# A hybrid encoder layer on eight cores: one token block loaded ahead of the query weights, and keys projected ahead of queries

## The chip, the cores and the metric

The kernel runs on 8 cores of one Trainium2 chip. Each core takes one half (2,048 tokens) of one of four sequences; nothing is exchanged between cores. The time is that of the device, in microseconds (us), of the slowest core.

## What is computed

The reference, cut to what matters here:

```python
h = rmsnorm(x, norm1_g)
z = h @ w_in            # q | k | v of 512 columns each, Fourier input, memory q, three gates
qa = rmsnorm(na_q.reshape(B, S, 8, 64), na_q_g)     # queries and keys normed per head of 64
ka = rmsnorm(na_k.reshape(B, S, 8, 64), na_k_g)
y_na = neighbourhood_attention_2d(qa, ka, va, na_rpb) @ w_na_o
mem_kv = rmsnorm(mem, mem_norm_g) @ w_mem_kv        # 256 memory tokens: keys and values
...
x = x + (g0 * y_na + g1 * y_f + g2 * y_mem) @ w_out
x = x + jnp.square(jax.nn.relu(rmsnorm(x, norm2_g) @ w_ff1)) @ w_ff2
```

The change touches the first part alone: norm of the tokens, projection to q, k and v, and the projection of the memory tokens.

## The kernel before

Engines are programmed separately and meet only at semaphores; each runs its own list in the order in which it is written. TensorE multiplies, ScalarE makes squares and reciprocal roots, VectorE scales and copies out of PSUM, GpSimd (POOL) and SyncE issue transfers.

**Blocks.** Tokens come in 17 blocks of 256 (1 MB each, float32). Block 5 is the memory tokens, the others are of x. Three buffers `xb` hold them, so block 3 goes where block 0 was. A block passes four steps: load (`load_block`, SyncE), squares (`token_squares`, ScalarE, L1169), their sum by a product with ones (`token_sums`, TensorE, L710), root (`token_rstd`, ScalarE, L1176 and L1178), and scaling into the bf16 store `HT` (`token_scale`, VectorE, L1443, eight operations, each of which raises the semaphore `v_h` by one). "Block 3 scaled" is `v_h` at 32.

**Items.** The projections are a list `ITEMS` that is walked by all three engines. ("v", t, 0) is the values of 128 tokens (L762); ("k", a, hp) and ("q", a, hp) are 128 columns of keys or queries for tokens 512a to 512a+511 (L767), and need blocks 2a and 2a+1; ("mk", ...) and ("mv", ...) project the memory tokens (L755, L764). An item is 8 matmuls into PSUM bank i mod 5, and waits until the item five places back has been taken out. For keys and queries, ScalarE squares the result (L1185), TensorE sums it per head (L719), ScalarE makes the root (L1193, L1195) and VectorE scales it away (`take`, L1473); values are copied (L1451). `_mixed` takes one of each of its lists in turn. What an item needs of the blocks is one line:

```python
    last = a // 2 if kind == "v" else min(2 * a + 1, 8)
```

**Tables.** `SUMS_AFTER` says after which item the sums, root and scaling of a block come, on every engine (item 8: block 3; item 12: block 4; item 15: block 5). `SQ_AFTER` says after which item ScalarE makes the squares of a block (item 7: block 3). `CAST_AFTER` says after which item a set of weights is turned from float32 to bf16.

**Weights.** The weights of v, k and q (2 MB each, in two halves) are loaded by `load_w(0)`, `load_w(1)`, `load_w(2)` into a staging area and cast by `cast_w`: those of q by two operations of VectorE (L1498, L1501), which raise `v_cw` to 3 and 4. The staging area of q is where the weights of the memory projection (`wkv`, 2,048 KB of bf16 from 4 MB of float32) go later, so GpSimd waits for `v_cw` at 4 before it issues that load (L552). The first item that needs `wkv` is ("mk", 0, 0), item 28.

**SyncE's list** is: constants, block 0, weights of v, block 1, weights of k, block 2, then (after the first cast on both engines, `v_cw` and `a_cw` at 1) the weights of q, then blocks 3, 4, ..., each n of them once block n - 3 has been scaled.

Of the kernel before, what the change touches and what calls it, by code (L numbers as in the profile page):

```python
# [37 lines left out]
def pair_column(i, side):  # L38

    return OCT[side][i // 16][i % 2] + i % 16 // 2  # L40
# [38 lines left out]
NBLK = 17  # L79
# [4 lines left out]
def _mixed(*lists):  # L84

    return [it for its in zip(*lists) for it in its]


def _tb(kind, tb):
    return [(kind, tb, hp) for hp in range(4)]  # L90


def _vt(t0, n=4):
    return [("v", t, 0) for t in range(t0, t0 + n)]


_K1, _Q1, _K2, _Q2, _K3, _Q3 = _tb("k", 1), _tb("q", 1), _tb("k", 2), _tb("q", 2), _tb("k", 3), _tb("q", 3)
ITEMS = (_vt(0) + _tb("k", 0)[:3] + _vt(4, 1) + _tb("k", 0)[3:] + _vt(5, 1) + _tb("q", 0)[:2] + _vt(6, 1) + _tb("q", 0)[2:] + _vt(7, 1)
         + _mixed(_K1, _Q1, _vt(8)) + [("mk", 0, 0), ("mv", 0, 0), ("mk", 0, 2), ("mv", 1, 0)]
         + _mixed(_K2[:2], _Q2[:2], _vt(12, 2)) + _mixed(_K2[2:], _Q2[2:]) + _Q3 + _mixed(_K3[:2], _K3[2:], _vt(14, 2))  # L100
         + [("k", 4, 0), ("k", 4, 2)] + _vt(16, 2))
NORMED = [i for i, it in enumerate(ITEMS) if it[0] in ("k", "q", "mk")]
UNIT = {i: u for u, i in enumerate(NORMED)}
NU1 = len(NORMED)
LAST_MEM = ITEMS.index(("mv", 1, 0))
LAST_Q = ITEMS.index(("q", 3, 3))

# [2 lines left out]

SUMS_AFTER = {0: 1, 4: 2, 8: 3, 12: 4, 15: 5, 19: 6, 22: 7, 25: 8, 28: 9, 31: 10, 34: 11, 37: 12, 40: 13, 43: 14, 46: 15, 49: 16}
SQ_AFTER = {3: 2, 7: 3, 10: 4, **{i: n + 1 for i, n in SUMS_AFTER.items() if 4 <= n < NBLK - 1}}
CAST_AFTER = {1: 1, 7: 2}
WU_AFTER = (34, 41)


def h_block(n):

    return n if n < MEM_BLK else n - 1
# [6 lines left out]

BIAS_AT = len(ITEMS) - 4

# [35 lines left out]
def gate_products(G):  # L164

    return 4 * G if G < 3 else 12 + 7 * (G - 3)
# [15 lines left out]
def build():  # L182
# [30 lines left out]
    with st:  # L213
# [4 lines left out]
        def sem(n):  # L218
            return st.enter_context(nc.semaphore(n))
# [163 lines left out]
        a_sq, p_ss, a_ln, a_rs, v_h = sem("a_sq"), sem("p_ss"), sem("a_ln"), sem("a_rs"), sem("v_h")  # L383
# [66 lines left out]
        def sync_prog(e):  # L450
            def load_w(n):
                wi, stage = WORDER[n]
                e.dma_start(out=wst[stage][0], in_=wqkv_d[wi, 0]).then_inc(d_wa[wi], 16)
                e.dma_start(out=wst[stage][1], in_=wqkv_d[wi, 1]).then_inc(d_wb[wi], 16)

            def load_halves(n):
                e.dma_start(out=xb[n][:, 0:1024], in_=xt_d[n][:, 0:1024]).then_inc(d_xa[n], 16)
                e.dma_start(out=xb[n][:, 1024:2048], in_=xt_d[n][:, 1024:2048]).then_inc(d_x[n], 16)

            def load_block(n):  # L460
                src = memt_d if n == MEM_BLK else xt_d[h_block(n)]
                e.dma_start(out=xb[n % 3], in_=src).then_inc(d_x[n % 3], 16)


            e.dma_start(out=cst[:], in_=cst_d).then_inc(d_cst, 16)
            e.dma_start(out=vec[:], in_=vecs_d).then_inc(d_cst, 16)
            load_halves(0)
            load_w(0)
            load_halves(1)
            load_w(1)  # L470
            load_block(2)
            e.wait_ge(v_cw, 1)
            e.wait_ge(a_cw, 1)
            load_w(2)
            for n in range(3, NBLK):
                e.wait_ge(v_h, 8 * (n - 2))
                load_block(n)
            for i in range(32):
                e.wait_ge(a_x, i + 1)
                for c2 in range(2):  # L480
                    e.dma_start(out=xsc_d[pair_column(i, c2)].rearrange("a j e -> (a j) e"), in_=Xr[i % 4][c2 * 64:(c2 + 1) * 64, :]).then_inc(d_xo[i % 4], 16)
            e.wait_ge(v_pm, 64)
            e.dma_start(out=ftab, in_=tab_d).then_inc(d_tab, 16)
            e.wait_ge(p_o, 64)
            e.dma_start(out=cwf, in_=cwf_d).then_inc(d_cwf, 16)
            for s in range(4):
                e.wait_ge(d_xo[s], 32 * 8)
            e.wait_ge(p_u, 32)
            for a in range(2):
                e.dma_start(out=upper[a * 64:(a + 1) * 64], in_=xsc_d[:, a].rearrange("c (k j) e -> c k (j e)", k=8)).then_inc(d_xt, 16)  # L490
            def load_x(tb):
                for h in range(2):
                    e.dma_start(out=x1[tb][:, :, h * 256:(h + 1) * 256], in_=xt_d[2 * tb + h].rearrange("p (k t) -> p k t", k=8)).then_inc(d_xr[tb], 16)

            def load_x0(lo, hi, done):
                for h in range(2):
                    e.dma_start(out=x1[0][:, lo:hi, h * 256:(h + 1) * 256], in_=xt_d[h].rearrange("p (k t) -> p k t", k=8)[:, lo:hi, :]).then_inc(done, 16)

            e.wait_ge(p_g, gate_products(21))
            load_x0(0, 6, d_xr[0])  # L500
            e.wait_ge(g_ad, 64)
            load_x0(6, 8, d_xr0b)
            e.wait_ge(p_y, 96)
            for tb in range(1, 4):
                load_x(tb)
            for i in range(32):
                tb, d = i // 8, i % 8
                if d % 2 == 1 and i < 30:
                    e.wait_ge(v_f2, 7 * 32 + i + 1)
                    e.dma_start(out=y[tb, :, d - 1:d + 1, :], in_=x1[tb][:, d - 1:d + 1, :]).then_inc(d_y, 16)  # L510
                elif i >= 30:
                    e.wait_ge(v_f2, 7 * 32 + i + 1)
                    e.dma_start(out=y[tb, :, d, :], in_=x1[tb][:, d, :]).then_inc(d_y, 16)
            e.wait_ge(d_y, 17 * 16)


        def gpsimd_prog(e):
# [48 lines left out]
            copy_queries(0, 1)  # L566
            e.wait_ge(p_it, len(ITEMS))
            e.dma_start(out=nabi[1], in_=nabi_d[1]).then_inc(d_nabi[1], 16)
# [129 lines left out]
        def tensor_prog(e):  # L698
# [14 lines left out]
            def head_sums(i):  # L713
# [3 lines left out]
                e.wait_ge(f_sq, u + 1)  # L717
                mat = ones if ITEMS[i][0] == "mk" else blk64
                e.matmul(ps[5 + u % 2][:], lhsT=mat, rhs=hsq[u % 2], start=True, stop=True).then_inc(f_s, 1)  # L719
# [438 lines left out]
        def scalar_prog(e):  # L1158
# [39 lines left out]
            def cast_w(n):  # L1198
                wi, stage = WORDER[n]
                e.wait_ge(d_wb[wi], 16)  # L1200
                e.activation(out=wqkv[wi][:, :, 256:512], in_=wst[stage][1], func=AF.Copy).then_inc(a_cw, 1)
# [20 lines left out]
            for i in range(len(ITEMS)):  # L1222
# [4 lines left out]
                if i in SUMS_AFTER:  # L1227
                    token_rstd(SUMS_AFTER[i])
                if i in CAST_AFTER and CAST_AFTER[i] == 1:
                    cast_w(1)  # L1230
# [205 lines left out]
        def vector_prog(e):  # L1436
# [68 lines left out]
            for i in range(len(ITEMS)):  # L1505
# [4 lines left out]
                if i in SUMS_AFTER:  # L1510
                    token_scale(SUMS_AFTER[i])
                if i in CAST_AFTER:
                    cast_w(CAST_AFTER[i])
                if i in WU_AFTER:
# [418 lines left out]
```

## Time and profile before

| | |
|---|---|
| time, median of 3 runs | 1085.01 us (1084.24 to 1085.65) |
| the profiled execution, its own time | 1083.34 us |
| its span on the slowest core (core 5) | 1081.6 us (the eight: 1079.1 to 1081.6) |
| TensorE busy | 1034.0 us, 96% of the span |
| VectorE, ScalarE, GpSimd busy | 741.6, 560.9, 318.6 us |
| mean granted TensorE clock | 0.994 |

Times in the rows are microseconds from the start of the span of the core. PE is TensorE, ACT is ScalarE, DVE is VectorE, SPq and POOLq are the queues of SyncE and GpSimd. In a timeline a row merges like instructions in a run; the square brackets hold the idle time of the engine before it and who ended it. Since the engines take their lists in order, a late item holds back all that stands behind it.

### The profile page before, as it was taken

What the parts mean: (1) busy time and instruction counts of PE and PEld (TensorE: products, weight loads), DVE (VectorE), ACT (ScalarE), POOL (GpSimd) and SP (SyncE); (2) the same over time, 40 slices, a digit from 0 to 9 for tenths busy, and PEclk for the clock granted to TensorE, in tenths of its full rate; (3) what the DMA queues carried; (4) which work ended last, traced back from release to release, by engine and by line L of the source; (5) the groups of instructions that cost most, each with busy time, mean ns of one, the idle gap of its engine ahead of it and who ended that gap; (6) DMA issues with size and microseconds to landing.
All of it is one profiled execution on the core that took longest, in us unless ns stands there. A gap on an engine that the chain in (4) does not pass through costs nothing.

```text
span 1081.6 us, 19582 instructions; the slowest of 8 cores (1079.1 to 1081.6 us)
## 1 busy us (share of the span) xinstructions
PE 1034.0 (96%) x5502; PEld 503.7 (47%) x5502; DVE 741.6 (69%) x1254; ACT 560.9 (52%) x1028; POOL 318.6 (29%) x407
## 2 busy tenths in 40 slices
PE   3899999999998989999999999999999999999998
PEld 2445456666544543444444444444444444444443
DVE  3577867666666776676766477577777777777777
ACT  3688889999697422333333345334444444444430
POOL 0000154450331286667673200523030404040000
PEclk9999999999999998999999999999999999999999
DMA  8685643553393413040311682204031222222007
GB/s 270 218 218 189 186 81 73 102 104 75 52 234 68 72 20 59 1 79 2 59 21 58 180 171 59 40 2 78 15 64 33 47 40 40 40 40 40 1 13 299
DMA packets 30630, 93.01 MB, mean 86 GB/s; under 512 B 2880, under 2 KB 15296, under 8 KB 24768
## 3 DMA queue, kind: packets, MB, share of 16 engines
q0 software_dynamic: 9376, 40.90, 21.6%
q1 hardware_dynamic: 21152, 50.86, 15.0%
q8 instruction: 50, 0.82, 0.3%
q14 instruction: 52, 0.43, 0.1%
HBM read 117.96 MB, written 12.58 MB: 121 GB/s over the span
## 4 chain that ended last, share of the span: by engine, by line
PE 85%; ACT 6%; issue 4%; DVE 3%; DMA 1%; ACTq 0%; SPq 0%; DVEq 0%
PE ps L1145 20%; PE ps L1074 16%; PE ps L987 12%; PE ps L1038 5%; PE ps L1065 5%; PE ps L801 4%; PE ps L1035 3%; PE ps L1093 3%; PE ps L767 2%; PE ps L826 2%; PE ps L996 2%; PE ps L762 2%; PE ps L839 1%; ACT arena L1274 1%; DMA arena<-w_qkv 1%
## 5 line engine op out<-in xcount | busy, mean ns | idle before, releaser
L1145 PE MATMUL ps<-arena 128*128 128x512 bf16 x1024 | 223.5, 379 | 0.0
L1727 DVE TENSOR_TENSOR arena<-ps,arena 128x512 f32<-128x512 f32 x256 | 173.3, 689 | 44.1 <-DVE arena L1727 29.2
L1074 PE MATMUL ps<-arena 128*128 128x512 bf16 x784 | 171.5, 379 | 0.0
L1145 PEld LDWEIGHTS ps<-arena 128*128 128x128 bf16 x1024 | 100.2, 98 | 120.8
L987 PE MATMUL ps<-arena 128*128 128x512 bf16 x588 | 133.0, 384 | 5.2 <-DVE arena L1626 5.2
L1074 PEld LDWEIGHTS ps<-arena 128*128 128x128 bf16 x784 | 76.7, 98 | 92.5
L1386 ACT ACTIVATE arena<-ps 128x512 f32<-128x512 f32 x28 | 16.7, 597 | 168.0 <-PE ps L1074 168.0
L622 POOL TENSOR_TENSOR arena<-arena 128x512 f32<-128x512 f32 (+1 forms) x64 | 79.2, 1267 | 53.2 <-DVE arena L1651 53.1
L987 PEld LDWEIGHTS ps<-arena 128*128 128x128 bf16 x588 | 57.9, 99 | 76.5 <-issue 8.9
L1651 DVE TENSOR_TENSOR arena<-arena,ps 128x512 f32<-128x512 f32 x96 | 65.4, 685 | 23.2 <-PE ps L1038 12.9
L604 POOL TENSOR_TENSOR arena<-arena 128x512 bf16<-128x512 bf16 x60 | 68.1, 1163 | 27.7 <-PE ps L996 18.4
L1404 ACT ACTIVATE arena<-arena 128x512 bf16<-128x512 f32 x112 | 70.5, 630 | 10.6 <-ACT arena L1399 0.4
L1351 ACT ACTIVATE arena<-ps,vec 128x512 f32<-128x512 f32 x54 | 37.0, 687 | 70.2 <-PE ps L987 52.6
L1274 ACT ACTIVATE arena<-ps 128x512 bf16<-128x512 f32 (+1 forms) x136 | 72.5, 615 | 1.4 <-PE ps L826 1.3
L801 PE MATMUL ps<-arena 128*128 128x512 bf16 x256 | 66.5, 383 | 3.8 <-ACT arena L1285 3.1
L1564 DVE TENSOR_TENSOR arena<-arena 128x1024 bf16<-128x1024 bf16 (+2 forms) x64 | 45.8, 716 | 34.3 <-ACT arena L1274 17.2
L1443 DVE SCALAR_TENSOR_TENSOR arena<-arena,vec 128x256 bf16<-128x256 f32 x136 | 55.5, 480 | 7.8 <-ACT arena L1178 7.7
L1065 PE MATMUL ps<-arena 128*128 128x512 bf16 x256 | 60.2, 379 | 0.0
L767 PE MATMUL ps<-arena 128*128 128x512 bf16 x256 | 59.5, 379 | 0.2
L1038 PE MATMUL ps<-arena 128*128 128x512 bf16 x256 | 58.2, 381 | 0.0
L1399 ACT ACTIVATE arena<-ps 128x512 f32<-128x512 f32 x56 | 32.7, 584 | 28.7 <-PE ps L1074 28.7
L1351 ACT ACTIVATE arena<-arena,vec 128x512 f32<-128x512 f32 x42 | 28.1, 715 | 34.1 <-DVE arena L1639 33.1
(165 smaller groups left out, 1573.7 us busy)
## 6 DMA issues: line engine op xcount, KB each, us to landing
arena<-xT SPq DMA_DIRECT2D x20, 1024.0 KB, 10.4
arena<-w_ff POOLq DMA_DIRECT2D x16, 1024.0 KB, 8.8
y<-arena SPq DMA_DIRECT2D x15, 512.0 KB, 3.3
arena<-w_qkv SPq DMA_DIRECT2D x6, 1024.0 KB, 15.1
arena<-w_gate POOLq DMA_DIRECT2D x12, 512.0 KB, 5.9
arena<-nabias_e POOLq DMA_DIRECT2D x4, 1024.0 KB, 10.4
xscratch<-arena SPq DMA_DIRECT2D x64, 64.0 KB, 2.2
arena<-xscratch SPq DMA_DIRECT2D x2, 2048.0 KB, 28.4
```

Of the source, the lines that this page charges most:

```text
L604: e.tensor_tensor(out=out, in0=x, in1=y, op=op).then_inc(g_gw, 1)
L622: e.tensor_tensor(out=x if pos == 1 else mT[:, dc, tb * 512:(tb + 1) * 512], in0=x, in1=y, op=ALU.add).then_inc(g_ad, 1)
L767: ins = e.matmul(out, lhsT=w, rhs=h_rows(k, 8 * a, 8), start=(k == 0), stop=(k == 7))
L801: ins = e.matmul(out, lhsT=HT[:, k, i:4096:32], rhs=wu[:, k, :], start=(k == 0), stop=(k == 7))
L987: ins = e.matmul(gate_bank(j)[:], lhsT=lhsT[:, k, :], rhs=rhs[:, k, :], start=(start and k == 0), stop=(k == 3), skip_group_check=True)
L1038: ins = e.matmul(branch_bank(j)[:], lhsT=wo[pos][:, k, half * 128:(half + 1) * 128], rhs=att[:, k, tsl], start=(k == 0), stop=(k == 3))
L1065: ins = e.matmul(out_bank(w)[:], lhsT=wout[:, k, d * 128:(d + 1) * 128], rhs=mT[:, k, tb * 512:(tb + 1) * 512], start=(k == 0), stop=(k == 7))
L1074: ins = e.matmul(bank_of(P, j)[:], lhsT=lhsT[:, k, (P % 2) * 128:(P % 2) * 128 + 128], rhs=rhs[:, k, :], start=(start and k == 0), stop=(k ...
L1145: ins = e.matmul(second_bank(i)[:], lhsT=w2s[c % 2][:, fc, d * 128:(d + 1) * 128], rhs=aTb[n % 2][:, fc, (i // 8) * 512:(i // 8) * 512 + 512],
L1274: e.activation(out=PTr[par][:, bi * 512:bi * 512 + ncol], in_=ps[SCORE_BANKS[use % 4]][:, 0:ncol], func=AF.Exp).then_inc(a_e, 1)
L1404: e.activation(out=aTb[n % 2][:, fc, half * 512:half * 512 + 512], in_=t, func=AF.Square).then_inc(a_at, 1)
L1727: e.tensor_tensor(out=x1[tb][:, d, :], in0=second_bank(i)[:], in1=x1[tb][:, d, :], op=ALU.add).then_inc(v_f2, 1)
```

## The change

The four key items of tokens 512 to 1023 change places with the four query items of tokens 0 to 511: the keys are now items 10, 11, 13 and 14, the queries are among items 16 to 27. `SUMS_AFTER` and `SQ_AFTER` stay as they are. The cast of the query weights moves from behind item 7 to behind item 12. SyncE loads block 3 ahead of the query weights.

```diff
-ITEMS = (_vt(0) + _tb("k", 0)[:3] + _vt(4, 1) + _tb("k", 0)[3:] + _vt(5, 1) + _tb("q", 0)[:2] + _vt(6, 1) + _tb("q", 0)[2:] + _vt(7, 1)
-         + _mixed(_K1, _Q1, _vt(8)) + [("mk", 0, 0), ("mv", 0, 0), ("mk", 0, 2), ("mv", 1, 0)]
+ITEMS = (_vt(0) + _tb("k", 0)[:3] + _vt(4, 1) + _tb("k", 0)[3:] + _vt(5, 1) + _K1[:2] + _vt(6, 1) + _K1[2:] + _vt(7, 1)
+         + _mixed(_tb("q", 0), _Q1, _vt(8)) + [("mk", 0, 0), ("mv", 0, 0), ("mk", 0, 2), ("mv", 1, 0)]
...
-CAST_AFTER = {1: 1, 7: 2}
+CAST_AFTER = {1: 1, 12: 2}
...
             load_block(2)
+            e.wait_ge(v_h, 8)
+            load_block(3)
             e.wait_ge(v_cw, 1)
             e.wait_ge(a_cw, 1)
             load_w(2)
-            for n in range(3, NBLK):
+            for n in range(4, NBLK):
```

VectorE, from the scaling of item 6 on (L1473 takes a key or query item, L1451 copies a value item, L1443 is the scaling of a block, L1498 and L1501 the cast of the query weights). Before:

```order
L1473 SCALAR_TENSOR_TENSOR arena<-ps1,vec,arena 128x512 [waits f_ex]
L1451 CAST arena<-ps2 128x8x64 [waits p_it]
L1498 CAST arena<-arena 128x8x256 [waits d_wa0]
L1501 CAST arena<-arena 128x8x256 [waits d_wb0]
L1443 SCALAR_TENSOR_TENSOR arena<-arena,vec 128x256 [waits a_rs]
```

The same place in the changed kernel, whose lines are two further down, on to the scaling of block 4 and the first operation of the cast:

```order
L1475 SCALAR_TENSOR_TENSOR arena<-ps1,vec,arena 128x512 [waits f_ex]
L1453 CAST arena<-ps2 128x8x64 [waits p_it]
L1445 SCALAR_TENSOR_TENSOR arena<-arena,vec 128x256 [waits a_rs]
L1445 SCALAR_TENSOR_TENSOR arena<-arena,vec 128x256 x7
L1475 SCALAR_TENSOR_TENSOR arena<-ps3,vec,arena 128x512 [waits f_ex]
L1453 CAST arena<-ps4 128x8x64 [waits p_it]
L1475 SCALAR_TENSOR_TENSOR arena<-ps0,vec,arena 128x512 [waits f_ex]
L1475 SCALAR_TENSOR_TENSOR arena<-ps1,vec,arena 128x512 [waits f_ex]
L1453 CAST arena<-ps2 128x8x64 [waits p_it]
L1445 SCALAR_TENSOR_TENSOR arena<-arena,vec 128x256 [waits a_rs]
L1445 SCALAR_TENSOR_TENSOR arena<-arena,vec 128x256 x7
L1500 CAST arena<-arena 128x8x256 [waits d_wa0]
```

The two casts left the place ahead of the scaling of block 3 and stand behind the scaling of block 4. SyncE's queue, from the load of block 2 on, first before and then with the change (a row 128x2048 from xT is a block):

```order
L462 DMA arena<-xT 128x2048
L453 DMA arena<-w_qkv 128x2048 [waits v_cw,a_cw]
L454 DMA arena<-w_qkv 128x2048
L462 DMA arena<-xT 128x2048 [waits v_h] x2
L462 DMA arena<-memT 128x2048 [waits v_h]
```

```order
L462 DMA arena<-xT 128x2048
L462 DMA arena<-xT 128x2048 [waits v_h]
L453 DMA arena<-w_qkv 128x2048 [waits v_cw,a_cw]
L454 DMA arena<-w_qkv 128x2048
L462 DMA arena<-xT 128x2048 [waits v_h]
L462 DMA arena<-memT 128x2048 [waits v_h]
```

One block has moved ahead of the two halves of the query weights. TensorE's and ScalarE's rows keep their order; what differs on TensorE is what an item waits for (items 10 and 11 waited for two blocks, `v_h` at 16, and now wait for four, `v_h` at 32).

## Rows read from the trace of the kernel before

**Rows 1.** The page, part 1: busy time of the engines.

```profile
PE 1034.0 (96%) x5502; PEld 503.7 (47%) x5502; DVE 741.6 (69%) x1254; ACT 560.9 (52%) x1028; POOL 318.6 (29%) x407
```

**Rows 2.** Timeline of TensorE, core 5: start, length, operation, idle before it.

```profile
27.44 5.30 PE L762 MATMUL ps<-arena 128*128 128x512 bf16 x16 [3.83 <-DVE arena L1443]
...
40.27 1.89 PE L762 MATMUL ps<-arena 128*128 128x512 bf16 x8 [1.04 <-DVE arena L1443]
...
45.89 1.03 PE L710 MATMUL ps<-arena,cst 128*128 128x256 bf16 x8 [1.79 <-ACT arena L1169]
...
48.49 0.38 PE L719 MATMUL ps<-arena,cst 128*128 128x512 bf16 x1
48.71 3.62 PE L767 MATMUL ps<-arena 128*128 128x512 bf16 x16
...
59.26 0.38 PE L719 MATMUL ps<-arena,cst 128*128 128x512 bf16 x1 [0.45 <-ACT arena L1185]
...
62.51 3.62 PE L767 MATMUL ps<-arena 128*128 128x512 bf16 x16
...
66.92 1.89 PE L762 MATMUL ps<-arena 128*128 128x512 bf16 x8
```

**Rows 3.** Timeline of VectorE, core 5.

```profile
36.49 3.25 DVE L1443 SCALAR_TENSOR_TENSOR arena<-arena,vec 128x256 bf16<-128x256 f32 x8 [2.94 <-ACT arena L1178]
...
45.21 1.22 DVE L1498 CAST arena<-arena 128x2048 bf16<-128x2048 f32 x1
46.34 1.22 DVE L1501 CAST arena<-arena 128x2048 bf16<-128x2048 f32 x1
48.07 3.25 DVE L1443 SCALAR_TENSOR_TENSOR arena<-arena,vec 128x256 bf16<-128x256 f32 x8 [0.51 <-ACT arena L1178]
...
57.41 3.25 DVE L1443 SCALAR_TENSOR_TENSOR arena<-arena,vec 128x256 bf16<-128x256 f32 x8
```

**Rows 4.** Timeline of ScalarE, core 5: squares and root of block 3.

```profile
43.75 1.89 ACT L1169 ACTIVATE arena<-arena 128x2048 bf16<-128x2048 f32 x1
...
47.55 0.42 ACT L1178 ACTIVATE arena<-arena 128x256 f32<-128x256 f32 x1
```

**Rows 5.** Core 5, issue of block 3 in SyncE's timeline; its time to landing.

```profile
19.55 7.94 SPq L462 DMA_DIRECT2D arena<-xT  x2
...
arena<-xT SPq DMA_DIRECT2D x1, 1024.0 KB, 18.7
```

**Rows 6.** Core 5 by windows: busy by engine, then granted clock, DMA share, GB/s.

```profile
28.00:30.00 2.00, 2.00 (x7) 0.70 (x5) 0.82 (x1) 1.04 (x2) 0.00 (x0) 0.55 0.97 303
...
44.00:46.00 2.00, 0.21 (x2) 0.13 (x2) 2.00 (x3) 2.00 (x2) 0.00 (x0) 1.00 0.56 234
...
50.00:170.00 120.00, 113.69 (x642) 60.27 (x640) 89.29 (x183) 103.33 (x169) 23.13 (x67) 1.00 0.61 159
```

**Rows 7.** Timeline of TensorE, core 5, the first sums of squares.

```profile
10.73 1.01 PE L710 MATMUL ps<-arena,cst 128*128 128x256 bf16 x4 [10.73 <-ACT arena L1162]
...
21.70 1.04 PE L710 MATMUL ps<-arena,cst 128*128 128x256 bf16 x8
```

**Rows 8.** Timeline of TensorE, core 0, the items 2 and 3.

```profile
27.82 6.54 PE L762 MATMUL ps<-arena 128*128 128x512 bf16 x16 [3.83 <-DVE arena L1443]
```

**Rows 9.** Core 5, the load of the memory weights: GpSimd's timeline; time to landing.

```profile
48.20 1.03 POOL L552 DMA_DIRECT2D arena<-w_mem_kv  x1 [47.50 <-DVE arena L1501]
...
arena<-w_mem_kv POOLq DMA_DIRECT2D x1, 2048.0 KB, 26.3
```

**Rows 10.** Timeline of TensorE, core 5: item 28, the first that needs them.

```profile
88.73 1.91 PE L755 MATMUL ps<-arena 128*128 128x256 bf16 x16
```

**Rows 11.** The same load on core 1, then on core 3; the span of core 3.

```profile
arena<-w_mem_kv POOLq DMA_DIRECT2D x1, 2048.0 KB, 22.2
...
arena<-w_mem_kv POOLq DMA_DIRECT2D x1, 2048.0 KB, 28.0
...
core 3: 1079.2 us, clock 0.995
```

## The prediction

> **What bounds the kernel now.** I read the page first: TensorE is busy for 96% of the span [rows 1], and its idle time lies mostly in the first 60 us, where the change is. So the question is what TensorE waits for there, and I read its timeline for that stretch, then those of the engines that release it. In [rows 2] the reader is to see three pauses (3.83 us ahead of item 2, 1.04 ahead of item 7, 1.79 ahead of the sums of block 3) and then, from 45.89 on, work without a break until a pause of 0.45 us at 59.26. In that unbroken stretch lie the query items 10 and 11 (16 matmuls, 48.71), which need only blocks 0 and 1. Meanwhile VectorE scales block 3, from 48.07 to 51.32 [rows 3]. The queries are what TensorE does while block 3 is being made ready.
>
> Next, what holds block 3. Its load is issued behind block 2 and the query weights, at 19.55, and takes 18.7 us: it has landed at about 38.3 [rows 5]. Its squares start at 43.75, with ScalarE not idle before them [rows 4]. The data lie there for 5.5 us; what is awaited is the place in ScalarE's list (behind item 6, which hangs on item 7 at 40.27 and so on block 2). The root is made by 47.97 [rows 4], and VectorE, idle for 0.51 us, starts at 48.07.
>
> **The change part by part.**
>
> *Load of block 3 ahead of the query weights.* It removes no wait that TensorE feels: the squares come at their place in the list, and not at the landing. The new wait on SyncE (block 0 scaled) is the one that block 3 had before, and is over before 19.55; only the query weights queue behind it. They follow one block later, and were cast first at 45.21 [rows 3]; now the cast comes after 60. Cover is ample on both sides: zero.
>
> *Cast taken from ahead of the scaling of block 3.* The casts (45.21 to 47.56) ended before the root of block 3 was there. Without them VectorE idles 2.9 us where it idled 0.51, and starts at the same 48.07. Gain: zero, at most the 0.10 us between 47.97 and 48.07.
>
> *Keys as items 10 and 11: the first term.* They need block 3 scaled, which is at 51.32. From the end of a scaling to the start of the item that waits for it passed 0.53 us for block 2 (36.49 + 3.25 = 39.74, item 7 at 40.27). So item 10 starts at 51.85 instead of 48.71: **3.1 us** lost, with 2.6 as the bound if no time passed in between. It isn't won back: behind item 10 come the same numbers of matmuls, squares and roots as before, each chained to item 10, and the only slack left is small pauses like the 0.45 us at 59.26, which TensorE owes to ScalarE, itself chained to the same items. Core 0, the second slowest, has the same 3.83 us ahead of item 2 [rows 8]: these pauses are made by the lists, and not by the core.
>
> *The clock: the second term.* TensorE now stands still for about 3 us, with as much work between that pause and the one of 1.79. After the pause of 3.83 us the granted clock was 0.55 over 28 to 30 us, the lower level (1.2 GHz) for most of it; after the one of 1.79 it was 1.00 [rows 6]. Pauses before 20 us tell nothing, since the clock had not risen yet: four matmuls took 1.01 us at 10.73 and eight of the kind 1.04 at 21.70 [rows 7]. Of the two that do tell, 3.1 is nearer to 3.83, so I take it that the clock falls. What it costs is in [rows 2]: the 16 matmuls at 27.44 took 5.30 us, the 16 at 48.71 took 3.62, a loss of 1.68; on core 0 they took 6.54 [rows 8], a loss of 2.92. Of 1.68, some tenth goes into the pause of 0.45. I take **1.6 us**, bounds 0 and 2.9.
>
> *Cast behind the scaling of block 4.* That scaling starts at 57.41 with no idle time before it and ends at 60.66. The cast adds 1.22 + 1.22 less overlap, 2.35 us, ahead of the takes of items 13, 14 and 15 and the scaling of block 5. The first is over by 63.8 (all of it later by the first two terms, as is what waits for it); TensorE needs it for item 18, at 66.92 [rows 2]: hidden with 3 us to spare. The takes catch up in VectorE's idle time, and block 5 is scaled 0.5 us later (the take behind take), wanted only by item 28; block 8 is loaded by so much later, hidden. The first query item, now item 16 (62.51), needs the first half of the cast, at 61.9: hidden by 0.6 us; if that went, it would cost what the cast is late.
>
> *Load of the memory weights: the third term.* GpSimd waits for the end of the cast, then issues (47.56 to 48.20, 0.64 us) [rows 9]. The cast now ends at 60.66 + 2.35 = 63.0, the issue is at 63.65, all plus the first two terms. The load took 26.3 us on core 5 [rows 9], so it lands at 89.95, and item 28 wants it at 88.73 [rows 10], plus the same terms. Before, it had 14 us to spare; now it is **1.2 us** late. On core 1 it took 22.2 us (2.9 us in time), on core 3 28.0 (2.9 us late, but that core ends 2.4 us earlier) [rows 11]. Bounds 0 and 2.9. The blocks that are loaded beside it come as often as before, so I keep the duration.
>
> The Trainium skill ("DMA: Bandwidth & Descriptors", the section on the anatomy of one DMA from GpSimd) puts such a transfer at a fixed 2.0 us plus its bytes at 436 GB/s, by which an estimate for 2,048 KB is 6.8 us and the third term would be nothing. The row has 26.3 us for it, on a core whose transfer engines are shared with the blocks and which casts on the way, and I go by the row.
>
> *Sum.* 3.1 + 1.6 + 1.2 = 5.9 us, of which some 0.2 may go into the small pauses. The profiled execution's own time would go from 1083.34 to 1089.1. It was 1.67 us below the median of the runs shown, 1085.01; against that median I forecast **1090.7 us**.
>
> **The rivals.**
>
> *A. The memory weights arrive in time.* The landings on three cores differ by 5.8 us, and a core with a short one would lose nothing. For: core 1's 22.2 [rows 11]; and by the page's formula it would be so on all. Against: the slowest core has 26.3. Sum 4.7: 1089.7.
>
> *B. The clock holds.* The pause is shorter than the only one after which it fell. Sum 3.1 + 1.2: 1089.3; with A as well, 1088.1.
>
> *C. The memory weights are later still.* On the slowest core they take core 3's 28.0 us or more, and that pause, of 2.9 us, lowers the clock again: 3.1 + 1.6 + 2.9 = 7.6, with a second fall of 1.6 it is 9.2. Time 1092.6 to 1094.2.
>
> *D. Faster: the wait ahead of item 10 gives the other engines a head start.* TensorE is busy for 113.69 of the 120 us from 50 to 170 [rows 6], so it idles 6.31 us there, in small pauses that it owes to ScalarE and VectorE. If these two, unburdened for 3 us, ran ahead and stayed ahead, the pauses would close; from 3.1 us closed on the change gains, and with all closed, the clock kept and the weights in time it ends 6.3 - 3.1 = 3.2 us below: 1081.8. Against: ScalarE and VectorE can't run ahead, since what they work on is the result of item 10 and those behind it, at most five banks deep.
>
> *E. About level*: as D, but only 1 to 5 us of the pauses close. Time 1083 to 1087.
>
> **How the numbers follow.** The forecast (all three terms) has 0.4, A 0.3, B 0.13, C 0.1, D 0.02, E 0.05. About 0.2% (2.2 us) is what a measurement of this kernel can tell from no change. The forecast, A, B and C all lie above that: slower 0.93; E is half within it, together with smaller misreadings 0.05; faster 0.02. The range goes from B with A, 1088.0, to the middle of C, 1093.5; what is left out is E, D and the end of C.
>
> **What the profile after would show.** Item 10 (L769 there, 16 matmuls) starts near 51.85 with a pause of about 3 us before it, put down to L1445 of VectorE; the scaling of block 3 stays at 48.07 and its squares at 43.75, although the block lands some us sooner than at 38.3. The matmuls of item 10 take about 430 ns each, the clock in the window 52 to 56 is near 0.5. VectorE's casts stand near 65 and GpSimd's load near 68. TensorE pauses at item 28 for about a us, at 93.4. From there on the two timelines run parallel, some 6 us apart. The prediction is wrong if item 10 starts before 50, if TensorE does not pause ahead of it, or if the distance of the two timelines shrinks behind item 28.

## The result, and the profile after

The change made the kernel **slower**: 1092.23 us, median of 4 runs (1091.42 to 1092.46), against 1084.62 us for the kernel before, measured beside it (4 runs, 1083.53 to 1085.65). The ratio is 1.0069, with a 95% interval of 1.0052 to 1.0086: 7.6 us lost where 5.7 had been forecast. The direction was right; 1092.2 lies in the upper part of the range of 1088.0 to 1093.5. The profiled execution itself took 1092.36 us, where its working gave 1089.1.

In some executions of any kernel here the cores of one die, or of both, show a lower granted clock and a longer span: medians and ratios leave such executions out, and the mean span, defined next, leaves out only such dies. The mean span of a kernel is the mean of the spans of all the cores that are left, over all its executions; I give it beside the time because three of the kernels below (e1, e5, e7) have only one or two runs in their time. It was 1080.4 us for the kernel before and 1087.4 for the change (+7.0); the mean span of an experiment is given as its distance from before.

The page of the changed kernel, its first line and its part 1 (span, then busy time of the engines), for [rows 1]:

```profile
span 1090.6 us, 19582 instructions; the slowest of 8 cores (1083.4 to 1090.6 us)
...
PE 1038.3 (95%) x5502; PEld 504.8 (46%) x5502; DVE 741.4 (68%) x1254; ACT 561.2 (51%) x1028; POOL 318.7 (29%) x407
```

The counts are the same, and the other engines' busy times as well. TensorE is busy for 4.3 us more with the same 5,502 matmuls, so part of the loss is matmuls at the lower clock; the rest of the 9.0 us by which the span grew is standing still.

The timeline of TensorE on core 5, for [rows 2] and [rows 10] (start, length, operation, idle before it):

```profile
46.42 1.03 PE L712 MATMUL ps<-arena,cst 128*128 128x256 bf16 x8 [1.79 <-ACT arena L1171]
...
49.02 0.38 PE L721 MATMUL ps<-arena,cst 128*128 128x512 bf16 x1
...
52.11 5.30 PE L769 MATMUL ps<-arena 128*128 128x512 bf16 x16 [2.71 <-DVE arena L1445]
...
64.25 0.38 PE L721 MATMUL ps<-arena,cst 128*128 128x512 bf16 x1 [0.35 <-ACT arena L1187]
...
91.98 1.89 PE L764 MATMUL ps<-arena 128*128 128x512 bf16 x8
...
95.72 0.38 PE L721 MATMUL ps<-arena,cst 128*128 128x512 bf16 x1 [1.85 <-ACT arena L1187]
...
97.43 3.38 PE L757 MATMUL ps<-arena 128*128 128x256 bf16 x16 [1.33 <-DMA arena<-w_mem_kv]
```

Read it beside [rows 2], row by row. The sums of block 3 start 0.53 us later than before (46.42 for 45.89), behind the same pause of 1.79. The next small product starts 0.53 later too (49.02 for 48.49). Then the timelines part. Item 10 should follow at 49.02 + 0.22 = 49.24 and starts at 52.11: 2.87 us lost, and the pause before it is put down to VectorE's scaling. Its 16 matmuls take 5.30 us for 3.62: 1.68 lost. At the small product of 64.25 (59.26 before) the distance is 4.99. At item 28 it is 97.43 - 88.73 = 8.70, so 3.7 us more have been lost on the way, 3.18 of it in two pauses at the end: 1.85 for ScalarE and 1.33 for the memory weights. Item 28 itself then takes 3.38 us where it took 1.91, another 1.47.

The timeline of VectorE, core 5, for [rows 3]:

```profile
48.60 3.25 DVE L1445 SCALAR_TENSOR_TENSOR arena<-arena,vec 128x256 bf16<-128x256 f32 x8 [2.78 <-ACT arena L1180]
...
62.41 3.25 DVE L1445 SCALAR_TENSOR_TENSOR arena<-arena,vec 128x256 bf16<-128x256 f32 x8
65.57 1.22 DVE L1500 CAST arena<-arena 128x2048 bf16<-128x2048 f32 x1
66.71 1.22 DVE L1503 CAST arena<-arena 128x2048 bf16<-128x2048 f32 x1
```

Block 3 is scaled at 48.60, which is 48.07 and the same 0.53; the pause before it has gone from 0.51 to 2.78 us. That the casts had left this place brought nothing forward. They end at 67.9 now.

SyncE's queue and the landing of block 3, for [rows 5]:

```profile
17.28 0.33 SPq L462 DMA_DIRECT2D arena<-xT  x1
```

```profile
arena<-xT SPq DMA_DIRECT2D x1, 1024.0 KB, 14.3
```

It lands at 31.6, 6.7 us sooner than before. ScalarE's timeline, for [rows 4], shows what that is worth, and what happens to two later blocks:

```profile
44.28 1.89 ACT L1171 ACTIVATE arena<-arena 128x2048 bf16<-128x2048 f32 x1
...
84.41 1.91 ACT L1171 ACTIVATE arena<-arena 128x2048 bf16<-128x2048 f32 x1 [0.17 <-DMA arena<-xT]
...
93.18 1.91 ACT L1171 ACTIVATE arena<-arena 128x2048 bf16<-128x2048 f32 x1 [1.93 <-DMA arena<-xT]
95.00 0.58 ACT L1187 ACTIVATE arena<-ps 128x512 bf16<-128x512 f32 x1
```

The squares of block 3 start at 44.28, at their place in the list, with the data lying there for 12.7 us. The squares of block 9, at 93.18, did wait for their data, 1.93 us; behind them stands the squaring of a query item at 95.00, and on that waits TensorE's product at 95.72.

GpSimd's timeline and the landing of the memory weights, for [rows 9]; then, in the same stretch, the loads of blocks 8, 9 and 10 on core 5:

```profile
68.56 1.03 POOL L554 DMA_DIRECT2D arena<-w_mem_kv  x1 [67.86 <-DVE arena L1503]
```

```profile
arena<-w_mem_kv POOLq DMA_DIRECT2D x1, 2048.0 KB, 28.7
...
arena<-xT SPq DMA_DIRECT2D x1, 1024.0 KB, 11.2
...
arena<-xT SPq DMA_DIRECT2D x1, 1024.0 KB, 11.9
...
arena<-xT SPq DMA_DIRECT2D x1, 1024.0 KB, 9.8
```

In the kernel before the same three blocks took 7.4, 5.9 and 6.2 us, the last two in these rows of its issues:

```profile
arena<-xT SPq DMA_DIRECT2D x1, 1024.0 KB, 5.9
...
arena<-xT SPq DMA_DIRECT2D x1, 1024.0 KB, 6.2
```

There the load of the memory weights had run beside blocks 6 and 7 instead, which took 11.7 and 10.6 us. The load slows whatever block shares the transfer engines with it, and has moved from blocks that nobody waited for to blocks that ScalarE was about to need: block 9, issued at 81.1, lands at 93.0. The weights themselves land at 68.56 + 28.7 = 97.3, and without its two pauses item 28 would have stood at 97.43 - 3.18 = 94.25. So on this core the landing of the weights sets the whole 3.18 us; the wait for ScalarE, itself owed to the slow block, lies inside it.

Core 5 by windows, for [rows 6] (busy by engine, then granted clock, DMA share, GB/s), behind the first pause and behind the last:

```profile
52.00:54.00 2.00, 1.89 (x6) 0.78 (x7) 1.12 (x2) 0.00 (x0) 0.00 (x0) 0.67 0.56 143
54.00:56.00 2.00, 2.00 (x6) 0.76 (x5) 0.00 (x0) 0.71 (x2) 0.00 (x0) 0.50 0.98 291
...
98.00:100.00 2.00, 2.00 (x12) 1.38 (x10) 1.35 (x2) 0.00 (x0) 0.00 (x0) 0.50 0.40 160
```

A granted clock of 0.50 is the lower level, 1.2 GHz. On all eight cores the pause ahead of item 10 was 2.71 us, and on all eight the 16 matmuls behind it took 5.08 to 5.30 us. The second fall came on cores 4, 5 and 6 only, where the weights were waited for (1.82, 1.33, 2.64 us): item 28 took 2.88, 3.38 and 3.44 us there, 1.91 on the five others. These three have the longest spans, 1089.9 to 1090.6 us. The core that lost least there (core 1, item 28 at 92.30 with two pauses of 0.27 and 0.19 ahead of it) has the shortest, 1083.4. The load of the memory weights took 27.1 us in the mean of the eight cores (25.5 to 28.7), and 24.5 before (22.2 to 28.0).

### The profile page after: what moved, and what is told of

Read it like the earlier page. It is cut to its first block, busy times and chain, and to the rows that moved or that the text cites. A ratio compares the mean times of both kernels' runs of the same rounds, so it can differ in the third digit from the quotient of the medians.

```text
span 1090.6 us, 19582 instructions; the slowest of 8 cores (1083.4 to 1090.6 us)
## 1 busy us (share of the span) xinstructions
PE 1038.3 (95%) x5502; PEld 504.8 (46%) x5502; DVE 741.4 (68%) x1254; ACT 561.2 (51%) x1028; POOL 318.7 (29%) x407
## 4 chain that ended last, share of the span: by engine, by line
PE 83%; ACT 5%; issue 4%; DMA 4%; DVE 3%; ACTq 0%; SPq 0%; DVEq 0%; POOLq 0%
PE ps L1147 20%; PE ps L1076 16%; PE ps L989 12%; PE ps L1040 5%; PE ps L1067 5%; PE ps L803 4%; DMA arena<-w_mem_kv 3%; PE ps L1095 3%; PE ps L1037 3%; PE ps L828 2%; PE ps L998 2%; PE ps L769 2%; PE ps L764 1%; DVE arena L1445 1%; PE ps L841 1%
## 5 line engine op out<-in xcount | busy, mean ns | idle before, releaser
L1729 DVE TENSOR_TENSOR arena<-ps,arena 128x512 f32<-128x512 f32 x256 | 173.3, 689 | 44.1 <-DVE arena L1729 28.2
L1401 ACT ACTIVATE arena<-ps 128x512 f32<-128x512 f32 x56 | 32.7, 584 | 28.7 <-PE ps L1076 28.7
L1475 DVE SCALAR_TENSOR_TENSOR arena<-ps,vec,arena 128x512 bf16<-128x512 f32 x36 | 26.7, 748 | 28.9 <-ACT arena L1197 28.9
## 6 DMA issues: line engine op xcount, KB each, us to landing
arena<-xscratch SPq DMA_DIRECT2D x2, 2048.0 KB, 28.7
```

Source lines behind the costliest of these rows:

```text
L1729: e.tensor_tensor(out=x1[tb][:, d, :], in0=second_bank(i)[:], in1=x1[tb][:, d, :], op=ALU.add).then_inc(v_f2, 1)
```

## The experiments

Two theories stood against each other. The first is the prediction's: three terms that add up, the wait for block 3, the clock behind it, and the memory weights. The rival has the later load cost nothing, so that what is lost beyond the first pause comes from somewhere else. "Before" is the kernel before, measured beside them: medians 1083.9 to 1084.1 us. That is some 0.6 us less than the 1084.6 beside which the change was measured, so a difference between the change's time and an experiment's is given twice where it matters: as it stands, and with each set against its own kernel before. Line numbers of an experiment are its own.

**e1: the change with the old place of the cast.** The changed kernel, but the query weights are cast behind item 7, and so the memory weights are loaded early.

```diff
-CAST_AFTER = {1: 1, 12: 2}
+CAST_AFTER = {1: 1, 7: 2}
```

> The changed kernel with the cast of the query weights back behind item 7 (one number). Theory: the loss has two parts, keys that wait for block 3 with the clock that falls on that pause, and the memory weights that are loaded too late and hold up blocks 8 and 9 beside them. This undoes the second part alone: TensorE's pause of about 2.7 us ahead of item 10 and its 5.3 us for 16 matmuls stay, GpSimd issues the memory weights near 49 us, item 28 starts without a pause near 93.5, and the time is 4.3 to 4.8 us above the kernel before (about 1089.2). Rival: what is lost behind item 12 comes from the exchange of keys and queries itself; then the time stays near 1092 and a pause stays ahead of item 28.

Measured: 1088.47 and 1088.77 us (two runs); mean span +4.4. TensorE on core 6, the slowest:

```profile
51.03 5.30 PE L769 MATMUL ps<-arena 128*128 128x512 bf16 x16 [2.71 <-DVE arena L1445]
...
92.65 1.91 PE L757 MATMUL ps<-arena 128*128 128x256 bf16 x16
```

The first two terms stand as they were, pause and slow matmuls. The end of the stretch has changed: no core has a pause between 75 us and item 28, for ScalarE or for the weights, and item 28 keeps its 1.91 us on all of them. The issue on core 6 is at 47.64 and the load takes 19.6 us. So what came behind the first two terms hangs on the place of the cast, and costs 3.5 us in the time of the slowest core (1092.2 against 1088.5 to 1088.8), 2.9 with each set against its own kernel before (+7.6 and +4.7), 2.6 in the mean span.

The profiles of the eight cores also say how it is made up. Item 28 starts on average at 88.5 us before, 92.6 in e1 and 95.5 with the change. Of the 2.9 between the last two, the marked pauses for the memory weights are 0.8 (6.18 over eight cores), and those for ScalarE and VectorE behind the slowed blocks are 1.1 (8.67 over eight cores). Of the rest, 0.7 is there already at item 10, which starts at 51.0 us on average in e1 and at 51.7 with the change, and so is none of the load's. The split is read and not tested: no kernel here slowed the blocks without the weights.

**e9: the cast behind item 9.** As e1, with a 9 for the 7, to see if the third term grows with every place by which the cast moves.

```diff
-CAST_AFTER = {1: 1, 12: 2}
+CAST_AFTER = {1: 1, 9: 2}
```

> The changed kernel with the cast of the query weights behind item 9: between its own place (item 12) and that of the kernel before (item 7). Theory: the memory weights cost nothing up to a threshold, which is where their landing meets item 28 and where blocks 8 to 10 have to be loaded beside them. Here they are issued near 56 us and land near 82, 10 us ahead of item 28; only the wait for block 3 and the clock remain: 1088.5, as with the cast behind item 7 (mean span of a core 4.4 us above the kernel before, where the changed kernel has 6.9). Rival: the cost grows evenly with the lateness of the cast; then this lies half way, near 1090.3 (mean span 5.7 above).

Measured: 1088.76 us, ratio 1.0045 (1.0031 to 1.0059); mean span +5.0. The issue on core 0 is at 56.65, nine us later than in e1, and item 28 waits for nothing. The time is that of e1, and no core has a pause for the weights: it's a threshold, not a slope. The mean span lies 0.6 above e1's, between the 4.4 expected and the rival's 5.7; no row ahead of item 28 shows where. The load may start some 9 us later for next to nothing; another 12 cost 2.8 to 3.5 in the time.

**e2: the old kernel with late memory weights.** The other side of e1: the third term alone. GpSimd waits until item 14 has been taken out before it issues the load.

```diff
             e.wait_ge(v_cw, 4)
+            e.wait_ge(v_it, 15)
             e.dma_start(out=wkv, in_=wview(w_mem_kv)).then_inc(d_wkv, 16)
```

> The kernel before, with only one more wait on GpSimd: the memory weights are issued after the take of item 14, near 64.7 us instead of 48.2. Items, casts and blocks are as before, and nothing waits ahead of item 10. Theory: the late load alone costs 3 to 6 us: it takes 28 us instead of 26.3, lands near 93 where item 28 wants it at 88.7, and slows the loads of blocks 8 to 10 beside it from 6 to about 11 us, so that ScalarE's squares of a block wait for data; a second fall of the clock is likely. Rival (the prediction's own third term): the load takes 26.3 us and holds nobody but item 28, 2.3 us late. Rival: the load hides, and the time is that of the kernel before within 1 us.

Measured: 1088.88 us, ratio 1.0039 (1.002 to 1.0059); mean span +3.1. GpSimd, ScalarE and TensorE on core 0:

```profile
66.10 1.03 POOL L553 DMA_DIRECT2D arena<-w_mem_kv  x1 [65.40 <-DVE arena L1452]
```

```profile
88.97 1.91 ACT L1170 ACTIVATE arena<-arena 128x2048 bf16<-128x2048 f32 x1 [1.66 <-DMA arena<-xT]
```

```profile
91.51 0.38 PE L720 MATMUL ps<-arena,cst 128*128 128x512 bf16 x1 [1.57 <-ACT arena L1186]
...
95.04 3.48 PE L756 MATMUL ps<-arena 128*128 128x256 bf16 x16 [3.15 <-DMA arena<-w_mem_kv]
```

The same picture as in the change, without any of its first two terms: squares that wait for a block, a product that waits for ScalarE, item 28 that waits for the weights and then runs at the lower clock. The load took 28.8 us. Five of the eight cores waited for the weights (1.85 to 3.40 us; their loads took 27.0 to 28.8), and on the three others, with 21.9 to 23.4, they came in time. The cast stands here where it stood before, so it is the late load that costs, and not VectorE's work on the cast. In the mean span the two halves add up: +4.4 (e1) and +3.1 (e2) make 7.5, where the change as a whole has +7.0. In the time they don't, +4.7 and +5.0 for a whole of +7.6: the time is that of the slowest core alone. The rival, by which a later load costs nothing, falls.

**e3: filler matmuls in the pause.** The changed kernel with 12 products of constants in TensorE's list ahead of the wait of item 10. They fill its pause with work, so the clock should hold while the wait stays.

```diff
+                if i == 10:
+                    for _ in range(12):
+                        e.matmul(out, lhsT=ones, rhs=cst[:].rearrange("p a b -> p (a b)"), start=True, stop=True)
                 e.wait_ge(v_h, 8 * blocks_needed(it))
```

> The changed kernel with 12 matmuls of constants added ahead of the wait of item 10, into the PSUM bank that item 10 then starts anew; TensorE is busy for 2.6 us of its pause. They change nothing that is computed. Theory: the pause costs its own length, and 1.7 us more since the granted clock falls after it. With the filler the clock stays at 1.00 from 52 to 56 us, the 16 matmuls of items 10 and 11 take 3.6 us instead of 5.3, item 10 starts at the same time, and the time is 1.5 us below the changed kernel (about 1090.7). Rival: ScalarE's chain sets the pace there anyway, and the time is the changed kernel's 1092.2.

Measured: 1089.4 us, ratio 1.0046 (1.0028 to 1.0064); mean span +4.5. TensorE on core 2:

```profile
49.20 2.75 PE L747 MATMUL ps<-cst 128*128 128x512 bf16 x12
...
52.08 3.61 PE L772 MATMUL ps<-arena 128*128 128x512 bf16 x16
...
95.09 2.60 PE L760 MATMUL ps<-arena 128*128 128x256 bf16 x16 [1.36 <-DMA arena<-w_mem_kv]
```

and the window behind the filler:

```profile
52.00:56.00 4.00, 3.92 (x19) 1.82 (x20) 1.08 (x2) 1.88 (x2) 0.00 (x0) 1.00 0.72 258
```

Item 10 starts where it did (52.08 for 52.11), and its 16 matmuls take 3.61 us on all eight cores, at a clock of 1.00. It was the standing still that lowered the clock, and with it gone the slow matmuls were gone. The kernel came out 2.5 us below the change in the mean span, and 2.8 in time (2.2 with each set against its own kernel before), where 1.5 was expected. Part of the surplus may be the third term: only three cores waited for the weights, 0.91 to 1.36 us, and only on core 2 did the clock fall a second time. Why it was less is not shown.

**e7: filler and early cast together.** With the filler and the cast behind item 7 only the first term is left.

> The changed kernel with the 12 matmuls of constants ahead of item 10 and the cast back behind item 7: of the three terms only the first, the wait for block 3, is left. They change nothing that is computed. Theory: 2.9 us above the kernel before (about 1086.8). Rival: if the clock's fall cost nothing on its own, 4.5 us above, as the one with the early cast.

Measured: 1085.1 us in its one run, 1.0 above the kernel before, where 1086.8 was expected; the mean span is +3.1, and +2.3 by the cores of that one run. Core 0:

```profile
46.45 2.75 PE L747 MATMUL ps<-cst 128*128 128x512 bf16 x12
49.33 3.61 PE L772 MATMUL ps<-arena 128*128 128x512 bf16 x15
```

By mean spans the terms come out one by one: +3.1 for the wait (e7), +1.3 to 1.9 for the clock (e1 and e9, less e7), +2.0 to 2.6 for the late load (the change, less e9 and e1). The first two hang on e7, with few executions; the rows of core 5 (2.87 and 1.68) are the firmer sizes for them.

**e4: the load order alone.** The kernel before, with block 3 loaded ahead of the query weights and nothing else.

```diff
             load_block(2)
+            e.wait_ge(v_h, 8)
+            load_block(3)
             e.wait_ge(v_cw, 1)
...
-            for n in range(3, NBLK):
+            for n in range(4, NBLK):
```

> The kernel before with the load order of the change alone: block 3 ahead of the query weights. Theory: block 3 lands near 32 us instead of 38, nobody takes it up sooner, its squares stay at 43.7, the query weights land near 38 and are cast at 45 as before: 1084.6 within 1 us, the pause of 1.79 us stays. Rival: the earlier landing shortens the pause ahead of the sums of block 3, 1 to 2 us faster.

Measured: 1083.3 us, ratio 0.9991 (0.9972 to 1.001): no change. The pause it might have closed is there on all eight cores; on core 2:

```profile
47.80 1.03 PE L712 MATMUL ps<-arena,cst 128*128 128x256 bf16 x8 [1.79 <-ACT arena L1171]
```

Block 3 lands early and waits for its place, as in the prediction.

**e8: the early steps alone.** If the place in the lists holds block 3, move the place: the kernel before, in its old load order, with the squares of block 3 behind item 4 and its sums behind item 6. The cast moves ahead of them, behind item 5, so that it isn't between them and the scaling.

```diff
-SQ_AFTER = {3: 2, 7: 3, 10: 4, ...
+SQ_AFTER = {3: 2, 4: 3, 10: 4, ...
-SUMS_AFTER = {0: 1, 4: 2, 8: 3, ...
+SUMS_AFTER = {0: 1, 4: 2, 6: 3, ...
-CAST_AFTER = {1: 1, 7: 2}
+CAST_AFTER = {1: 1, 5: 2}
```

> The kernel before with block 3's squares behind item 4, its sums behind item 6 and the cast behind item 5, but the old load order (block 3 behind the query weights, landing near 38 us). It tells what the load order is worth once somebody takes the block up early. Theory: ScalarE stands still from 36.4 to 38.3 for the landing, and the squares of items 5 and 6 queue behind it; item 7 comes about 1 us later than with the new load order, and of the 2.8 us gained there some 1 to 2 are lost: about 1082.5. Rival: the order of loads is worth nothing here either, the same 1081.

Measured: 1085.16 us, ratio 1.001 (0.9997 to 1.0023), no change, where 1082.5 was expected; mean span +0.3. ScalarE and TensorE on core 0:

```profile
38.12 1.91 ACT L1169 ACTIVATE arena<-arena 128x2048 bf16<-128x2048 f32 x1 [2.22 <-DMA arena<-xT]
```

```profile
40.66 0.38 PE L719 MATMUL ps<-arena,cst 128*128 128x512 bf16 x1 [2.13 <-ACT arena L1185]
...
42.78 2.55 PE L762 MATMUL ps<-arena 128*128 128x512 bf16 x7 [0.22 <-DVE arena L1473]
```

Now the landing does hold the squares, 2.22 us, and TensorE stands still for 2.13 (2.13 to 4.20 over the eight cores) and runs slowly after (7 matmuls in 2.55 us, where 7 take 1.67 at the full clock). The old pause has been exchanged for another, and a longer one than I had expected.

**e6: both.** e8's tables and e4's load order, queries still first.

> The kernel before, items unchanged (queries first), with the load order of the change, block 3's squares behind item 4, its sums behind item 6, the cast of the query weights behind item 5. Theory: what gains is block 3 ready early, and not which items come first. TensorE goes on from item 9 to item 10 near 45.9 us: 2.8 us below the kernel before, about 1081, and not slower than the same with keys first. Rival: the keys must come first to gain anything; then this one stays at the kernel before's time.

Measured: 1081.33 us, ratio 0.9978 (0.996 to 0.9996); mean span -3.0: faster than before. ScalarE and TensorE on core 0:

```profile
33.76 1.89 ACT L1171 ACTIVATE arena<-arena 128x2048 bf16<-128x2048 f32 x1
```

```profile
43.18 1.89 PE L769 MATMUL ps<-arena 128*128 128x512 bf16 x8
...
45.31 1.89 PE L769 MATMUL ps<-arena 128*128 128x512 bf16 x8 [0.24 <-issue]
```

The squares wait for nothing, and items 10 and 11 start at 43.18 and 45.31 without a pause to speak of. Neither edit gains alone (e4 0, e8 0); together they gain 3 us. Given the early steps, the load order is worth 3.8 us (1085.16 against 1081.33).

**e5 and e11: keys first, with block 3 made ready in time.** The changed kernel with the same early steps; e5 casts behind item 9, e11 behind item 7.

```diff
-SQ_AFTER = {3: 2, 7: 3, 10: 4, ...
+SQ_AFTER = {3: 2, 4: 3, 10: 4, ...
-SUMS_AFTER = {0: 1, 4: 2, 8: 3, ...
+SUMS_AFTER = {0: 1, 4: 2, 6: 3, ...
-CAST_AFTER = {1: 1, 12: 2}
+CAST_AFTER = {1: 1, 7: 2}
```

> The changed kernel with block 3 taken up early: its squares behind item 4 (not 7), its sums, root and scaling behind item 6 (not 8), the cast of the query weights behind item 9 (not 12). Theory: keys as items 10 and 11 cost their wait for block 3 only because its steps stand late in the lists; the block has landed near 32 us. Its squares run near 36.5, it is scaled near 46, item 10 starts near 46.5 (48.7 before the change, 52.1 after) with no pause above 0.7 us, the pause of 1.79 us ahead of its sums is gone, the clock stays, the memory weights are issued near 52 and are in time: 2 us below the kernel before, about 1082. Rival: the early squares only move the pause (to item 6's or 7's head sums, which wait for ScalarE), and the time is the kernel before's or above.

> Keys first, block 3 taken up early, the cast of the query weights behind item 7, as in the kernel before. Theory: the same as with the cast behind item 9 and as with queries first: 1081 to 1082, 2 to 3 us below the kernel before. Rival: the cast then stands ahead of the scaling that items 10 and 11 wait for and delays them by its 2.4 us: 1084.

Measured: e5 1081.5 us in one run, mean span -3.3; e11 1081.2 us, ratio 0.9973 (0.9962 to 0.9984), mean span -3.1. TensorE and VectorE of e11 on core 7:

```profile
45.08 1.89 PE L764 MATMUL ps<-arena 128*128 128x512 bf16 x8
...
47.33 3.61 PE L769 MATMUL ps<-arena 128*128 128x512 bf16 x16
```

```profile
43.78 3.30 DVE L1445 SCALAR_TENSOR_TENSOR arena<-arena,vec 128x256 bf16<-128x256 f32 x8
```

The scaling ends at 47.08 and item 10 starts at 47.33, without a pause. e11 has the lowest time here, 0.27% below before and 1% below the change. But e6, with the queries first, has 1081.3, which these runs can't tell from it: the gain is that of the early block 3, and putting the keys first adds nothing to it.

**e10: e11 with the late cast.** The cast behind item 12 again, so the third term on top of e11.

> Keys first and block 3 taken up early, but the cast of the query weights behind item 12, as the change has it. Theory: the late memory weights cost by themselves, with no pause ahead of item 10 as well: 2.5 to 5 us above the same kernel with the cast behind item 9 (1081.5), so about 1085, the gain of the early block 3 gone; a pause at item 28 and squares that wait for a block beside it. Rival: they cost only together with the late keys; then 1081.5.

Measured: 1082.76 us, ratio 0.9988 (0.9979 to 0.9997); mean span -2.1. The late cast costs 1.3 to 1.6 us here (against e5 and e11), where I had expected 2.5 to 5. Of eight cores one waited, core 4:

```profile
89.46 3.07 PE L757 MATMUL ps<-arena 128*128 128x256 bf16 x16 [2.88 <-DMA arena<-w_mem_kv]
```

With the late cast some 25.5 us pass from the issue to item 28, the waits left out, in the change as in e10, since both ends move together. What decides is how long the load takes: 28.2 us on this core, 23.6 to 26.2 on the others, which is just in time; with the change it was 25.5 to 28.7. Why it takes longer in the one kernel than in the other stays open.

## Why the prediction was right, and where it was not

**First term, the wait for block 3: right.** 3.1 us forecast; 2.87 on core 5, and +3.1 in the mean span with nothing else left (e7). Item 10 follows the end of the scaling by 52.11 - 51.85 = 0.26 us, where I had taken 0.53 from block 2; so the 2.87 lies half way between the forecast of 3.1 and its lower bound of 2.6.

**Second term, the clock: right.** 1.6 us forecast, 1.68 in the row. The choice between two pauses, 1.79 (clock kept) and 3.83 (clock lost), fell on the right side; 2.71 us was enough on all eight cores. e3 takes the cause away and with it the slow matmuls.

**Load order and casts at zero: right.** e4 shows the first. The second is in VectorE's rows: the scaling starts no earlier for the missing casts. That the late cast would be hidden from the items that need its weights held as well; TensorE has no pause there.

**Third term, the memory weights: wrong in size.** It was 1.2 us in the sum and measured 2.9 to 3.5 in the time of the slowest core, 2.6 in the mean span (e1). The step that failed is the last sentence of its working: "The blocks that are loaded beside it come as often as before, so I keep the duration." On core 5 the load took 28.7 us and not 26.3. That alone makes 1.2 + 2.4 = 3.6 us of the term, and the row has 3.18; and pauses of that size lower the clock, which made another 1.47. The 28.0 us of core 3 in [rows 11] was the warning. I had set it aside because that core ended 2.4 us early, but a long load was not a property of core 3: cores 4, 5 and 6 had 28.0 to 28.7 with the change, core 3 had 26.6. With durations that scatter by some 3 us over cores the slowest core will be one with a long load, since the time is that of the slowest. And it was not scatter alone: the mean of the eight cores went from 24.5 to 27.1 us with the later issue, and was 20.8 in e1. Why the duration changes so is not shown.

A second thing is missing from that step: what the load does to the others. On core 5 it lies within the 3.18 us, but on cores 0, 2, 3 and 7, which waited for the weights for 0.4 us or not at all, it is what made item 28 late (pauses of 0.7 to 1.4 us for ScalarE).

**Rival C is what happened on the slowest cores.** Its sum was 3.1 + 1.6 + 2.9 + 1.6 = 9.2 us, and the rows of core 5 have 2.87 + 1.68 + 3.18 + 1.47 = 9.2. Its time, 1094.2, lies above the 1092.2 measured, since it was set against a median of 1085.01 (1084.62 beside the change) and since the two timelines are 10.2 us apart at the end of item 28 but the span grew by 9.0: 1.2 us are made up later. Rival B falls, since the clock did not hold on any core. Rival A, the weights in time, is what cores 1, 2, 3 and 7 show, and core 0 nearly; it falls as an account of the time, which is that of the slowest core. D and E fall: the pauses behind item 10 did not close.

**A sign of being wrong that came, and luck in the number.** The prediction was to be wrong if the distance of the two timelines shrank behind item 28, and it did, from 10.2 to 9.0 us on core 5. It holds at 10.2 up to 319 us, so the pauses of this stretch did not close; it shrinks between 319 and 420 us, partly where TensorE runs slowly behind a pause of 5.2 us that both kernels have: 12 matmuls take 5.28 us before and 4.57 with the change. On other cores the distance grows in the same stretch (core 3 from 5.6 to 7.3), so this is scatter and no effect of the change that the runs show. But it flatters the forecast: the third term was less than half its measured size and no second fall of the clock was in the sum, and on this core 1.2 us of that are covered by a gain that nobody had forecast. That much of the time's place inside the range is luck.

**The price of the load by formula.** By the Trainium skill ("DMA: Bandwidth & Descriptors", the anatomy of one DMA from GpSimd) an estimate for this transfer was 6.8 us. The row of the change has 28.7, and over these kernels the load took 18.7 to 28.8. The neighbours are not all of it: another load of GpSimd in the kernel before, also of 2,048 KB and cast from float32, has no other load beside it (issued at 346.6 us on core 5; 15.2 to 17.8 us over the eight cores):

```profile
arena<-w_out POOLq DMA_DIRECT2D x1, 2048.0 KB, 17.6
```

The page and the rows differ, and the measurement decides. Whether the cast makes the rest of the difference no run shows.

## What to carry to other kernels

Before moving work to use data that "land earlier", ask what the step that consumes them waits for: here it was a place in ScalarE's and VectorE's lists, and neither the earlier load nor the earlier place gained anything until both were made (0 and 0 alone, 3 us together). A step that frees a buffer is also the start of the next load into it. Moving that step moves the load, and what the load slows moves with it; look at who is about to need the transfers that will run beside it, and not only at when it lands itself.

## What the runs showed of the hardware

- A pause of TensorE of 2.71 us put the clock at its lower level on all eight cores, and 16 matmuls behind it took up to 5.30 us for 3.62. The one of 1.79 us ahead of the sums of block 3 never did (e4, and [rows 6]). Two shorter ones close together did: 1.33 and 1.36 us on core 2 of e3 came ahead of 16 matmuls in 2.60 us where they take 1.91, and 0.45 and 1.82 us on core 4 of the change came ahead of the same 16 in 2.88. So the length of one pause alone doesn't tell.
- One 2,048 KB load with a cast from float32 took 18.7 to 28.8 us beside other loads, and one of the same size 15.2 to 17.8 with none beside it. The 1,024 KB loads of blocks beside it took 9.8 to 11.9 us on core 5, where those after it, or ahead of it, took 5.9 to 7.4.
- The same program on eight cores ended 7 us apart (1083.4 to 1090.6), where before they were 2.5 us apart. Of the 7 us some 2 stand already at item 10 (50.07 on core 1, 52.11 on core 5), and 4.6 come between item 10 and the end of item 28, nearly all in the waits that go with that load and in the slow matmuls behind them.
